# Value projection of a fused two-block layer: weight slots of half the input features for 512 columns, two banks per pair

### What is the reference?

```python
# first block; x is (1, 256, 1024), D = 1024
h = modulate(rmsnorm(x, norm1_g), sh1, sc1)
z = jnp.einsum('bsd,de->bse', h, w_in)        # pool 512 | q 1024 | k 1024 | v 1024 | f 16 | g_a 1024 | g_b 1024
u_pool, q, k, v, f_logit, g_a, g_b = ...      # g_a, g_b through a sigmoid
y_a = causal_pool_mixer(u_pool, w_pool, pool_scale)
y_b = forgetting_attention(q, k, v, log_sigmoid(f_logit + b_f))
x = x + gt1 * einsum('bsd,de->bse', g_a * y_a + g_b * y_b, w_out)
# ... expert lookup (peer_ffn), then a second block of feed-forwards, RWKV and differential attention
```

### What was edited?

A value slot now holds half of the input features (4 tiles of 128) for 512 columns. Two slots, a pair, make 512 columns of v; one product moves 512 columns, and the 24 products of a slot go to two full banks, one for each tile of 128 tokens. The first pair uses the banks 0 and 1, the second 3 and 7. Ahead of the first pair TensorE waits until banks 0 and 1 are both free. VectorE evacuates a pair after its second slot, with two copies of 512 columns. Slots 12 and 13 wait for one evacuation fewer.

```diff
--- before.py
+++ after.py
@@ -234,6 +234,9 @@
         att_stat = aux[:, 5120:5120 + 8 * 4].rearrange("p (b n) -> p b n", b=4)
 
 
+        WIN = BASE["w_in"]
+        Q0, K0, V0, U0, GA0, GB0 = WIN, WIN + 4, WIN + 8, WIN + 12, WIN + 14, WIN + 18
+
         def slot_source(n):
             for name, count in PHASES:
                 if BASE[name] <= n < BASE[name] + count:
@@ -243,6 +246,9 @@
                 return w.rearrange("(k p) c -> p k c", p=P)[:, :, c0:c0 + CW]
             if name == "w_in":
                 starts = [512 + CW * i for i in range(12)] + [0, 256] + [3600 + CW * i for i in range(8)]
+                if V0 <= n < U0:
+                    half, c0 = j % 2, 512 + 2 * D + (n - V0) // 2 * 512
+                    return A["w_in"][0].rearrange("(k p) c -> p k c", p=P)[:, 4 * half:4 * half + 4, c0:c0 + 512]
                 return columns(A["w_in"][0], starts[j])
             if name == "w_out":
                 return columns(A["w_out"][0], j * CW)
@@ -429,7 +435,7 @@
             else:
                 pe.wait_ge(S("w_lo"), n + 1)
             if number >= 2:
-                pe.wait_ge(S(f"proj_free{number % 2}"), number // 2)
+                pe.wait_ge(S(f"proj_free{number % 2}"), number // 2 - (n in (U0, U0 + 1)))
             if ready:
                 fresh_products(pe, b, wh, wl, hi, lo, mode, ready, 0 if n == 0 else None).then_inc(S("slot_done"), 1)
                 return
@@ -1270,14 +1276,33 @@
 
 
 
-        WIN = BASE["w_in"]
-        Q0, K0, V0, U0, GA0, GB0 = WIN, WIN + 4, WIN + 8, WIN + 12, WIN + 14, WIN + 18
+
+        VALUE_BANKS = [(0, 1), (3, 7)]
+
+        def value_products(pe, n):
+
+            m, half = divmod(n - V0, 2)
+            pe.wait_ge(S("w_lo"), n + 1)
+            if n == V0:
+                for b in range(2):
+                    pe.wait_ge(S(f"proj_free{b}"), projection_number(V0) // 2)
+            wh, wl = (w[n % WRING][:, :].rearrange("p (k c) -> p k c", k=4) for w in (w_hi, w_lo))
+            for tt in range(TT):
+                for k in range(4):
+                    for i, (a, w) in enumerate(((hh, wh), (hl, wh), (hh, wl))):
+                        mm = pe.matmul(bank[VALUE_BANKS[m][tt]][:, :], a[:, 4 * half + k, tt * P:(tt + 1) * P], w[:, k, :],
+                                       start=(half + k + i == 0), stop=(half == 1 and k == 3 and i == 2),
+                                       skip_group_check=True)
+            mm.then_inc(S("slot_done"), 1)
 
         def block1_pe(pe):
             pe.wait_ge(S("mod_dve"), MOD_DVE["sh1_sc1"])
             keep_warm(pe, 3)
             for n in range(WIN, WIN + 22):
-                project(pe, n, hh, hl, "T" if V0 <= n < U0 else "F", fresh_norm(pe, 0) if n == WIN else None)
+                if V0 <= n < U0:
+                    value_products(pe, n)
+                else:
+                    project(pe, n, hh, hl, "F", fresh_norm(pe, 0) if n == WIN else None)
                 if n in (8, 16):
                     mod_sum_pe(pe, n // 8)
                 if n in (9, 17):
@@ -1502,13 +1527,18 @@
 
         def block1_out(dve, n):
 
-            if K0 <= n < GA0:
+            if V0 <= n < U0:
+                m, half = divmod(n - V0, 2)
+                if half == 1:
+                    dve.wait_ge(S("slot_done"), n + 1)
+                    for tt in range(TT):
+                        dve.tensor_copy(vtok[:, tt, m * 512:(m + 1) * 512], bank[VALUE_BANKS[m][tt]][:, :])\
+                           .then_inc(S(f"proj_free{tt}"), 1)
+            elif K0 <= n < GA0:
                 b, free = evac_ready(dve, n)
                 two = b[:, :].rearrange("p (a t) -> p a t", a=2)
                 if n < V0:
                     v = dve.tensor_copy(kT[:, 2 * (n - K0):2 * (n - K0) + 2, :], two)
-                elif n < U0:
-                    v = dve.tensor_copy(vtok[:, :, CW * (n - V0):CW * (n - V0 + 1)], two)
                 else:
                     v = dve.tensor_copy(upool[:, 2 * (n - U0):2 * (n - U0) + 2, :], two)
                 v.then_inc(free, 1)
```

### What does the profiler show before the change?

The page is one execution under the profiler, slowest core; times in us unless marked ns, Lnnn a source line. Parts: engine busy times, 40 slices in busy tenths (PEclk is TensorE's granted clock), DMA queues, the critical chain, the costliest instruction groups (busy, mean ns, idle before and its releaser), DMA issues.

```text
span 2091.0 us, 30419 instructions
## 1 busy us (share of the span) xinstructions
PE 1895.3 (91%) x11687; PEld 1385.2 (66%) x11687; DVE 1321.6 (63%) x2197; ACT 808.5 (39%) x1285; POOL 603.3 (29%) x650
## 2 busy tenths in 40 slices
PE   6999888898777777789999998999999999989999
PEld 4997854443222222237888788888887788778887
DVE  4877796776667667556546765465547554676454
ACT  2436333222212211115345473444445534575443
POOL 1000267777777777742000003240000000020000
PEclk9999999999999999999999999999999999999999
DMA  9983599999999999997554330056555555425552
GB/s 353 357 290 96 181 350 407 409 409 409 410 409 409 409 410 406 409 347 218 189 181 140 101 101 4 4 172 198 193 181 181 171 190 182 158 63 182 183 193 106
DMA packets 251471, 510.35 MB, mean 244 GB/s; under 512 B 14811, under 2 KB 165037, under 8 KB 248285
## 3 DMA queue, kind: packets, MB, share of 16 engines
q1 hardware_dynamic: 173802, 233.95, 34.0%
q0 software_dynamic: 74416, 270.83, 32.8%
q10 hardware_dynamic: 3138, 4.00, 0.6%
HBM read 507.68 MB, written 1.05 MB: 243 GB/s over the span
## 4 chain that ended last, share of the span: by engine, by line
PE 60%; DMA 17%; POOL 9%; DVE 7%; issue 5%; ACT 3%; ACTq 0%; SPq 0%; DVEq 0%; POOLq 0%
PE bank_pair L760 22%; PE bank_pair L794 11%; PE bank_pair L443 10%; DMA hf<-in_peer_v,aux 6%; POOL big L1978 6%; DMA big<-in_peer_v,aux 5%; PE bank_pair L1850 3%; DMA aux<-in_peer_u,aux 2%; PE bank_pair L3225 2%; PE bank_pair L2720 2%; DMA big<-in_w_mod 1%; POOL hf L1978 1%; POOL aux L1978 1%; DMA big<-in_peer_u,aux 1%; DVE w_lo L354 1%
## 5 line engine op out<-in xcount | busy, mean ns | idle before, releaser
L354 DVE TENSOR_TENSOR w_lo<-w_raw,w_hi 128x2048 fp32r<-128x2048 f32 x196 | 449.1, 2292 | 259.1 <-ACT w_hi L349 258.7
L349 ACT ACTIVATE w_hi<-w_raw 128x2048 fp32r<-128x2048 f32 x196 | 374.4, 1911 | 223.6 <-PE bank_pair L760 109.0
L1850 PE MATMUL bank_pair<-big 128*128 128x512 f32 x676 | 335.6, 620 | 93.7 <-DMA big<-in_peer_v,aux 85.1
L1850 PEld LDWEIGHTS bank_pair<-big 128*128 128x128 f32 x676 | 115.8, 190 | 291.1 <-DMA big<-in_peer_v,aux 196.4
L2096 DVE SCALAR_TENSOR_TENSOR big<-big,bank_pair 128x1024 f32<-128x1024 f32 x172 | 209.7, 1219 | 128.7 <-DMA big<-in_peer_u,aux 127.9
L760 PE MATMUL bank_pair<-w_hi,hh 128*128 128x512 f32 x704 | 277.5, 396 | 3.1 <-DVE x L1654 1.7
L760 PE MATMUL bank_pair<-w_lo,hh 128*128 128x512 f32 x704 | 273.1, 389 | 0.0
L760 PE MATMUL bank_pair<-w_hi,hl 128*128 128x512 f32 x704 | 265.6, 390 | 0.2 <-DVE hl L695 0.2
L1978 POOL DMA_INDIRECT big<-in_peer_v,aux x172 | 166.5, 968 | 67.0 <-issue 30.4
L1978 POOL DMA_INDIRECT big<-in_peer_u,aux x172 | 162.7, 946 | 74.6 <-issue 47.0
L443 PE MATMUL bank_pair<-hh,w_hi 128*128 128x256 f32 x560 | 160.7, 287 | 1.0 <-DVE w_lo L354 0.5
(11 more groups left out here) (516 smaller groups left out, 3258.4 us busy)
## 6 DMA issues: line engine op xcount, KB each, us to landing
w_raw<-in_ffn_w_in SPq DMA_DIRECT2D x176, 512.0 KB, 4.7
w_raw<-in_ffn_w_out SPq DMA_DIRECT2D x44, 1024.0 KB, 4.9
big<-in_w_mod SPq DMA_DIRECT2D x24, 1024.0 KB, 8.1
w_raw<-in_w_in SPq DMA_DIRECT2D x22, 1024.0 KB, 9.4
w_raw<-in_rwkv_w_rkv SPq DMA_DIRECT2D x12, 1024.0 KB, 5.3
w_raw<-in_peer_w_query SPq DMA_DIRECT2D x8, 1024.0 KB, 5.7
w_raw<-in_w_kv SPq DMA_DIRECT2D x8, 1024.0 KB, 5.1
w_raw<-in_w_out SPq DMA_DIRECT2D x4, 1024.0 KB, 5.1
```

What stands on the lines that cost most here:

```text
L349: act.activation(to, w_raw[i][:, :], ACT.Copy).then_inc(S("w_hi"), 1)
L354: dve.tensor_tensor(lo, w_raw[i][:, :], hi.bitcast(F32), ALU.subtract).then_inc(S("w_lo"), 1)
L1850: mm = pe.matmul(bank[4 + 2 * tt + half][:, :], diag[:, r % VDIAGS, :], ring_rows[turn % RROWS][:, half * 512:(half + 1) * 512], start=(r ...
```

### What were the times without the change?

| | |
|---|---|
| time, median of 3 | 2093.81 us |
| profiled execution | 2092.89 us, span 2091.0 us |
| mean granted TensorE clock | 0.989 |
| TensorE busy | 1895.3 us (91%) |
| VectorE busy | 1321.6 us (63%) |
| ScalarE busy | 808.5 us (39%) |
| `project`, share of the chain that ended last | L443, 10% |
| `project`, products with the weights as moving operand (slots 8 to 11) | 192, from 87.9 to 113.6 us |

### What happened to the run time?

About level: a run takes 0.27% more time than it did.

The changed kernel takes 2099.77 us (median of 42 runs, 2091.56 to 2107.11), the kernel before, in the same comparison, 2092.02 us (42 runs, 2088.2 to 2103.36). The ratio is 1.0027, with a 95% interval of 1.0016 to 1.0038: a loss of 3.3 to 7.9 us, 5.6 us at the middle. The medians lie further apart, by 7.75 us, the means by 5.7 us. Both kernels spread over 15 us, so the place of the loss is read from the traces. The profiled execution took 2101.94 us, span 2100.0 us, mean granted clock 0.980.

What follows compares the result with a forecast made beforehand. TensorE was taken to set the pace, its chain running straight into attention. A 3.8 us pause minus 1.1 us from wider products gave 2.7 us more: 2093.8 + 2.7 = 2096.5 us, range 2092.0 to 2101.5.

Steps and rivals of the forecast that it cites:

- the wait that the forecast put first: At slot 8, the first value product waits until banks 0 and 1 are both free; TensorE stands still 3.8 us.
- the case against the forecast: Behind the pause the granted clock falls, costing 2.4 us; with runs 2 us up in the spread, 2101 us; slower: 0.14.
- The pause itself: Before slot 8, TensorE idle from about 87.95 to 91.75 us, 3.8 us, or some tenths less if weight loads land earlier.
- The gain of the wide products: In the four value slots, 24 products of 512 columns replace 48 of 256: 0.27 us less each, about 1.1 us.
- a fall of the clock: Behind the pause, 4.7 us at the lower clock would cost 2.4 us; held less likely than not.
- the pause that it took for comparison: TensorE's rest from 280 to 285 us, behind which clocks of 0.50 and 0.86 cost 1.4 us more.
- The later waits: After the first value product, waits cost nothing: four separate banks, two evacuations per pair equal two single ones, weights split ahead.

Runs made afterwards that it cites:

- the one overfilled: The changed kernel with 16 products nobody reads ahead of the wait for both banks; 2099.06 us against 2090.25 us for the kernel before, ratio 1.0035.

### Why was the prediction right, and which step of it failed?

The forecast was 2096.5 us, 0.13% more and called no change, in a range of 2092.0 to 2101.5; measured were 2099.77 us and a ratio of 1.0027. The direction holds, and so does the wait that the forecast put first; the size was 2.7 us where the stage shows 4.5 us and the runs 5.6 us (3.3 to 7.9). That the time fell inside the range is in part luck: the forecast started from 2093.81 us, 1.8 us above what 42 runs gave for the kernel before, and the range reached up to 2101.5 us only because it took in the case against the forecast, pause and slow clock together at 2101 us. A pause and a slow clock are what happened.

**The main cause is the new wait for both banks.** The value weights come in four slots, 8 to 11. The first of them now needs bank 1, which holds the last keys, until VectorE copies them out; VectorE does so at 91.00 us, 3 us after they are finished, because a weight sum and two subtractions stand ahead of the copy. TensorE rests 3.6 us, and the granted clock then falls to 0.50. With this one wait put into the kernel before, and nothing else, the same pause of 3.60 us and the same 0.50 appeared, and attention started 6.1 us later. With the change kept but its products put into banks that nothing holds, the pause and the fall were gone, and attention started 1.3 us earlier than before (172.8 against 174.1 us).

**The pause itself was foreseen.** Forecast were 3.8 us of rest and a first value product at about 91.75 us; it came at 91.83, after 3.59 us idle and 3.97 us later than in the kernel before.

**The gain of the wide products was foreseen.** Forecast were 1.1 us for four slots, from 5.49 us for 24 products of 512 columns against 5.76 us for 48 of 256. Slots 10 and 11 took 10.91 us instead of 11.52 and slot 9 5.67 instead of 5.94; without a pause, with the products in other banks, slot 8 took 5.47 instead of 5.92, and the four slots together gained 1.3 us. The reason for so small a gain is that the columns stay the same: at full clock products of 256 columns start every 0.120 us and products of 512 every 0.228 us. Two narrow ones cost only 0.012 us more than a wide one, and 96 times that is 1.2 us. The Trainium skill, page "TensorE: Matmul & The Clock Gate", Part 1, section "Wait — 56ns, not 53.3ns?", gives columns over 2.4 GHz and about 2.5 ns for each of a row of products, from which 109 and 216 ns can be estimated here. This case shows 120 and 228 ns, 13 to 14 ns above columns over 2.4 GHz instead of 2.5, and the measurement decides; each product here also brings its own load of the stationary operand, and no run separates what that adds.

**The step that failed is the clock, which was left out of the sum.** The prediction held a fall of the clock for less likely than not, because the pause that it took for comparison, 5 us and more, was longer; it priced the fall at 2.4 us, but only in the case against itself, and put it at nothing in the sum. The clock did fall, to 0.50 from 94 to 96 us, and was back at 1.00 from 98 us on. Slot 8 took 7.32 us against 5.47 without the pause, 1.85 us more. When 8 products that nobody reads filled the pause, slot 8 began 0.1 us later and took 5.68 us with the clock at 1.00; so 1.64 us of the 1.85 are the clock's, and for the other 0.2 us no cause is shown. With 1.85 us added, the forecast's sum becomes 3.8 - 1.1 + 1.85 = 4.55 us against the 4.5 us of the stage, whose terms are 3.97 - 1.33 + 1.85: two small misses nearly cancel. The Trainium skill, page "TensorE: Matmul & The Clock Gate", Part 1, section "What's actually happening", says "the default state is throttled, and activity releases the throttle", with 1.2 and 2.4 GHz as the two states. The trace agrees on the two speeds: in the kernel with the wait alone, products of 256 columns started every 0.213 us behind the pause, which is 256 columns at 1.2 GHz, and every 0.120 us ahead of it.

**The later waits cost nothing, as forecast.** After the first value product every slot up to attention follows without a gap in the chain (91.83 to 178.79 us), the pair evacuations included.

**What stays open is the rest.** The middle of the measured loss is 1.1 us above the stage's 4.5 us, inside the interval. The profiled execution shows more than its stage: on top of the 4.5 us it loses 8.3 us between attention and the feed-forwards, and behind them it wins 3.8 us back, with a cause that stays open (12.8 us late at the last transposes, 9.0 us at the end). The 8.3 us lie at the expert lookup, whose query products ran at 0.50 in two stretches, 236 to 246 us and some 23 us up to 291 us. Of six profiled kernels three had this and needed 769.0 to 772.0 us from attention to the feed-forwards (the changed one, the one with the wait alone, the one overfilled), three had not and needed 760.5 to 760.7 us (the one before, the one with other banks, the one with 8 filling products). It does not come from the value products, since it appears with the old ones too. The three that had it are also the three whose attention starts latest (178.6 us or later against 177.1 or earlier). Mean clocks of 0.985 or less, the value of the overfilled kernel's profiled execution, occur in the kernel before in 7 of its 38 runs beside the experiments, all above 2096 us, but in 24 of 44 runs of the changed kernel. The mark is a rough one, as the fall in slot 8 lowers the mean of the changed kernel by about 0.001 in itself (an estimate: some 4 us at half clock in 2100). If those runs are the ones with slow query products, the wait costs more than its stage shows, by making them more frequent. Whether attention that starts later meets them more often was not tested, and one profile of each kernel cannot tell.

### What carries over to other kernels?

When a change makes an operation need several buffers at once, look up when the last of them is freed, in the queue of the engine that frees it, and not how long the copy takes: here the copy took 0.7 us and the wait for it 3.6. Price a rest of TensorE of this length twice, as idle time and as the slow products that can come behind it, and take the new buffers from those that nothing holds at that moment. Halving the number of products while the columns stay the same saves only the fixed part of each product that is saved, about 0.012 us here.

### What did the runs show of the hardware that was not expected?

A rest of 3.6 us was enough for the granted clock to fall, both times it occurred, but the fall came at different moments: the window from 90 to 92 us showed 0.54 in the kernel with the wait alone and 1.00 in the changed kernel, where it began within 92 to 94 us at 0.71. So the same pause cost 2.5 us behind it in one and 1.85 us in the other. Eight products that nobody reads, which left only 0.28 us of rest, kept it at 1.00.

The length of a rest did not decide alone. In attention both kernels rest for 2.5 us: in the kernel before, the products behind it (from 205.62 us) were granted 0.52 from 206 to 208 us, in the changed kernel (from 210.12 us) 1.00. Ahead of the query products both rest for 1.38 us: the kernel before kept 1.00 behind it (from 229.65 us), the changed kernel (from 233.93 us) was granted 0.54 from 236 to 238 us and 0.50 up to 246 us. What decides between two equal rests is not shown.

A float32 product of 256 columns shows as two instructions of 0.216 us each (32 in 6.91 us), where a rounded one takes 0.120 us.
